# Scores of a banded attention: two heads of a pair in the two row halves of TensorE instead of one product over zero-filled keys

## The chip, the cores and the metric

The kernel runs on one core of a Trainium2 chip. The metric is the device time of one execution in microseconds (us). A profile is a recording of one execution on the chip; its times count from the start of its span. The engines are TensorE (PE; its weight loads are shown apart as PEld), VectorE (DVE), ScalarE (ACT), GpSimd (POOL) and SyncE (SP). Each works through its own list of instructions in order and waits for the others at semaphores. TensorE multiplies a stationary operand, loaded as weights, with a moving operand and writes to PSUM, which has eight banks of 512 f32 columns over 128 partitions; the other operands lie in SBUF, also in 128 partitions. [...]

## The reference

One step of a decoder layer: a prompt of 512 tokens and eight single-token samples with caches go through one input projection into a recurrent group and an attention group of heads, then through an output projection, a normalization, a mixture of 32 experts and another normalization. The change touches the attention of the prompt, in blocks of 128 queries, each of which sees the keys of its own block and of the one before:

```python
N_HEADS = 8
N_KV_HEADS = 2
HEAD_DIM = 64
def window_attention_prompt(q, k, v, sinks):
    nb = T // BLOCK                                    # 512 / 128 = 4
    qb = q.reshape(Bn, nb, BLOCK, N_KV_HEADS, Q_PER_KV, HEAD_DIM)
    kb, vb = band(k), band(v)                          # previous block and own block
    s = jnp.einsum('bnqkgd,bnskd->bnkgqs', qb, kb).astype(jnp.float32) * (HEAD_DIM ** -0.5)
    ...
    p = sink_softmax(s, mask, sinks)
    o = jnp.einsum('bnkgqs,bnskd->bnqkgd', p.astype(vb.dtype), vb)
```

All inputs are f32.

## The kernel before

The program is written out by hand, one list for each engine; the order of the work is the order of the code, and every wait is a semaphore with a constant.

The queries lie in `qT`, with 128 partitions and four columns of tiles: tile `p` holds heads 2p and 2p+1, head 2p in partitions 0 to 63, head 2p+1 in partitions 64 to 127. Four heads share a key head, so pair `p` uses key head `p // 2`. The keys lie in `kTz` twice for each key head: copy `half` holds the 64 rows of the key in the partitions of that half and zeros in the other half. GpSimd clears `kTz` early (L535), and ScalarE copies the keys in as they leave the input projection (L755, eight copies).

`scores(b)` (L1477) computes the scores of block `b` (`kn` keys, 128 in block 0 and 256 after it) with one product for each pair: the stationary operand is the pair's 128 x 128 queries, the moving operand both copies of the keys side by side, 2 x `kn` columns. The zeros keep the heads apart. Pair `p` goes to bank `B[p]`, head 2p in its first `kn` columns and head 2p+1 in the next. Each f32 product shows in the trace as two weight loads and two matmuls, here called two passes.

VectorE's `mask_rows(b)` (L1050) reads each head out of PSUM, adds the mask, finds the row maximum (L1059, eight times a block) and hands on the exponent's shift `nb`. ScalarE's `exps(b)` (L775) takes the exponentials. VectorE (L1077, four heads, in `denominators`) and GpSimd (L562, four heads) divide by the sums. TensorE's `weigh(b)` transposes the weights (L1501), ScalarE copies them to `PT` (L794), and TensorE multiplies them with the values (L1510), with the two key heads in two column halves of the array. VectorE stores the result (L1085).

TensorE's list around the scores runs: last part of the input projection; `scores(0)`; four transposes for the samples (L1520, L1522); `scores(1)`; 16 small products of the samples (L1527 with 8 rows and L1528 with 128 rows, in turns), which wait for two copies that VectorE makes after `mask_rows(0)` (L1098, L1099); 16 products of the modulation (L1352), which wait for VectorE's store of the samples' result (L1107); then for each block `scores(b + 2)`, `weigh(b)` and more modulation. `first_lru_part` (L1545) ends the attention at 216.44 us. Behind it follow the output projection, the router and the experts, whose weights SyncE streams in as TensorE's steps release the buffers.

Of the kernel before, what the change touches and what calls it, by code (L numbers as in the profile page):

```python
# [26 lines left out]
P = 128  # L27
D = 1024
KD = D // P
T = 512  # L30
# [10 lines left out]
NH, NKV, HD = 8, 2, 64  # L41
# [25 lines left out]
def build(nc, A, O):  # L67
    ctx = ExitStack()
    with ctx:
# [12 lines left out]
        def row(name, shape, region, off, dt=F32):  # L82
            return place(name, shape, at[region] + off, dt)
# [13 lines left out]
        def late(name, shape, dt=F32):  # L97

            n = 4
            for d in shape[1:]:  # L100
# [55 lines left out]
        cT = row("cT", [P, KD, 32], "r", 96448)  # L156
        mT = row("mT", [P, 2, KD, NC], "r", 97472)
        qT = row("qT", [P, FW, NT], "r", 71744)
        kTz = row("kTz", [P, NKV, 2, T], "r", 57344)
        vtok = row("vtok", [P, TT, P], "r", 65536)  # L160
        kvT = row("kvT", [P, 2, NT], "r", 67584)
        PT = row("PT", [P, 2, NKV, G * P], "r", 80064)
        Pm = [row("P0", [P, NH, 2 * P], "r", 88256), row("P1", [P, NH, 2 * P], "h", 4 * NT * 4),
              row("P2", [P, NH, 2 * P], "r", 49152)]
# [82 lines left out]
        B = [ctx.enter_context(nc.psum_tensor(f"B{i}", [P, 512], F32)) for i in range(8)]  # L247
# [19 lines left out]
        consts, kz_zero = sem("consts"), sem("kz_zero")  # L267
# [203 lines left out]
        def _(pool):  # L471
# [52 lines left out]
            for j in range(KD, 3 * KD - 4):  # L524
                pool.wait_ge(ada_used, j - 3)
                if j == KD:
                    for g, a in enumerate(("w_rg_a", "w_rg_x")):
                        wv = A[a][0].rearrange("(f n) d e -> n d f e", n=2)
                        for n in range(2):
                            pool.dma_start(wrg[64 * n:64 * n + 64, g, :, 64 * n:64 * n + 64], wv[n]).then_inc(wrg_in, 16)  # L530
                pool.dma_start(ada[:, j % 4, :], wa[:, j % KD, (j // KD) * 2048:(j // KD + 1) * 2048]).then_inc(ada2_in[j % 4], 16)  # L531
                if j == 2 * KD:
                    pool.wait_ge(tab_init, 16)
                    pool.wait_ge(cT_ps, 1)
                    pool.memset(kTz[:, :, :, :], 0.0).then_inc(kz_zero, 1)  # L535
                    pool.memset(qz[:, :, :], 0.0).then_inc(kz_zero, 1)
            def late_bias_and_states():

# [124 lines left out]
        def _(act):  # L663
# [67 lines left out]
            for q, f in enumerate(ORDER):  # L731
                b0 = (q % 2) * 2
                if q < K_AT and q % 2 == 0:
                    act.wait_ge(win_ps, 2 * q + 1)
                    if f >= 2:
                        act.wait_ge(xc_ready, f - 1)
                    act.activation(xb[:, f % 2, CW - 1:CW - 1 + HALF], B[b0][:, 0:HALF], ACT.Copy).then_inc(zin_ready, 1)
                    act.wait_ge(win_ps, 2 * q + 2)
                    act.activation(xb[:, f % 2, CW - 1 + HALF:CW - 1 + T], B[b0 + 1][:, 0:T - HALF], ACT.Copy).then_inc(zin_ready, 1)
                    act.activation(xb[:, f % 2, S0 + CW - 1:CONV:CW], B[b0 + 1][:, T - HALF:NT - HALF], ACT.Copy).then_inc(zin_ready, 1)  # L740
                elif q < K_AT:
                    for h, (c0, cn) in enumerate(HALVES):
                        act.wait_ge(win_ps, 2 * q + h + 1)
                        act.activation(qT[:, f - 8, c0:c0 + cn], B[b0 + h][:, 0:cn], ACT.Copy).then_inc(q_ready, 1)
                elif q < GELU_AT:
                    if q == K_AT:
                        act.wait_ge(kz_zero, 2)
                        act.wait_ge(tab_init, 16)
                    for h, (c0, cn) in enumerate(HALVES):
                        act.wait_ge(win_ps, 2 * q + h + 1)  # L750
                        if q == K_AT:
                            cp = min(cn, T - c0)
                            for kv in range(NKV):
                                for half in range(2):
                                    act.activation(kTz[64 * half:64 * half + 64, kv, half, c0:c0 + cp],  # L755
                                                   B[b0 + h][64 * kv:64 * kv + 64, 0:cp], ACT.Copy)
                        act.activation(kvT[:, q - K_AT, c0:c0 + cn], B[b0 + h][:, 0:cn], ACT.Copy).then_inc(kv_ready, 1)
                else:
                    if q == GELU_AT:
                        act.wait_ge(lru_done, FW)  # L760
                    for h, (c0, cn) in enumerate(HALVES):
                        act.wait_ge(win_ps, 2 * q + h + 1)
                        act.activation(gel[:, q - GELU_AT, c0:c0 + cn], B[b0 + h][:, 0:cn], ACT.Gelu_apprx_tanh).then_inc(gelu_ready, 1)
                if 1 <= q <= K_AT:
                    lru_act((q - 1) // 2, (q - 1) % 2)
                if q == GELU_AT + 1:
                    copy_cached_keys()
                if q == GELU_AT + 2:
                    sample_exponentials()
# [112 lines left out]
        def _(dve):  # L882
# [138 lines left out]
            dve.wait_ge(vt_ps, 2)  # L1021
            dve.tensor_copy(tails[:, :, :], B[7][0:20, :].rearrange("p (f d) -> p f d", d=P)).then_inc(vt_ready, 1)

            dve.wait_ge(kz_zero, 2)
            dve.wait_ge(q_ready, 2 * FW)
            for kv in range(NKV):
                for half in range(2):
# [22 lines left out]
            def mask_rows(b):  # L1050

                keys = slice(0, 2 * P) if b else slice(P, 2 * P)
                kn = 2 * P if b else P
                if b >= 3:
                    dve.wait_ge(PT_ps, 2 + 4 * (b - 3))
                for h in range(NH):
                    if h % 2 == 0:
                        dve.wait_ge(S_ps, 4 * b + h // 2 + 1)
                    dve.tensor_tensor_reduce(out=Pm[b % 3][:, h, keys], in0=B[h // 2][:, (h % 2) * kn:(h % 2 + 1) * kn],  # L1059
                                             in1=mask[:, :, :].rearrange("p a k -> p (a k)")[:, keys], scale=1.0, scalar=NEG,  # L1060
                                             op0=ALU.add, op1=ALU.max, accum_out=mx[:, b % 2, h:h + 1]).then_inc(S_masked, 1)
                dve.wait_ge(S_masked, NH * (b + 1))
                link(dve.tensor_tensor(mx[:, b % 2, :], mx[:, b % 2, :], sinks8[:, 1, :], ALU.max))
                dve.tensor_scalar(nb[:, b % 2, :], mx[:, b % 2, :], -SCALE, None, ALU.mult).then_inc(nb_ready, 1)
                dve.wait_ge(nb_ready, 2 * b + 1)
                dve.tensor_tensor(es[:, b % 2, :], sinks8[:, 0, :], nb[:, b % 2, :], ALU.add).then_inc(nb_ready, 1)
# [264 lines left out]
        def _(pe):  # L1331
# [145 lines left out]
            def scores(b):  # L1477

                k0 = max(0, b - 1) * P
                kn = (b + 1) * P - k0  # L1480
                for p in range(NH // 2):
                    if b:
                        pe.wait_ge(S_masked, NH * (b - 1) + 2 * p + 2)
                    pe.matmul(B[p][:, 0:2 * kn], qT[:, p, b * P:(b + 1) * P], kTz[:, p // 2, :, k0:k0 + kn],  # L1484
                              start=True, stop=True).then_inc(S_ps, 1)

            def pt_count(b):
                return 0 if b == 0 else 2 + 4 * (b - 1)
# [245 lines left out]
```

## Time and profile before

| | us |
|---|---|
| median of three runs | 688.15 |
| lowest and highest run | 686.41, 690.07 |
| span of the profiled execution | 683.7 |

The profile's own execution is shown by its span, from its first to its last instruction; the runs' times also hold what lies around the span. In the span TensorE is busy for 543.3 us, VectorE for 230.6, ScalarE for 151.6 and GpSimd for 178.0. The attention of the prompt fills 168.9 to 216.4 us. Times in the rows below are in us from the span's start.

### The profile page before, as it was taken

To read this page: it belongs to the slowest core of one execution; us is meant where nothing else is said; L and a number is where in the kernel's file an instruction comes from. 1 tells how busy PE (TensorE), PEld (TensorE's weight loads), DVE (VectorE), ACT (ScalarE), POOL (GpSimd) and SP (SyncE) were. 2 spreads that over 40 slices of the span, in tenths; PEclk is the share of its full clock that TensorE was granted. 3 is DMA by queue.
4 is the path that set the end of the run, shared out by engine and by line. 5 is a ranking of instruction groups with operands and counts; after the bars stand their busy time and mean duration, and the time that the engine had idled before them with its cause. 6 is when DMAs were issued, how large, how long until landed. Compare 5 with 4: busy or idle time off the path is not lost.

```text
span 683.7 us, 7215 instructions
## 1 busy us (share of the span) xinstructions
PE 543.3 (79%) x2420; PEld 274.8 (40%) x2421; DVE 230.6 (34%) x530; ACT 151.6 (22%) x312; POOL 178.0 (26%) x204
## 2 busy tenths in 40 slices
PE   2639999999988799954049989989999979789470
PEld 1328777787534344313023333333333323233120
DVE  0421444232494477785301111111111101011295
ACT  1211444624565012211011111111111101011021
POOL 4200001000543464364531112112212111111075
PEclk9959999999899899986559999999999989999785
DMA  8991855500846802107649976539999999995611
GB/s 288 387 384 30 271 215 185 184 5 6 299 205 230 309 22 105 61 4 275 278 145 402 424 303 247 202 117 417 420 419 420 420 419 420 417 379 198 251 53 73
DMA packets 46005, 168.98 MB, mean 247 GB/s; under 512 B 13178, under 2 KB 22450, under 8 KB 30590
## 3 DMA queue, kind: packets, MB, share of 16 engines
q1 hardware_dynamic: 36682, 146.48, 54.8%
q0 software_dynamic: 8944, 21.87, 9.0%
q8 instruction: 27, 0.44, 0.3%
q10 hardware_dynamic: 340, 0.09, 0.1%
q14 instruction: 12, 0.10, 0.0%
HBM read 165.18 MB, written 18.32 MB: 268 GB/s over the span
## 4 chain that ended last, share of the span: by engine, by line
PE 57%; DVE 13%; DMA 12%; SPq 8%; issue 5%; ACT 3%; POOL 1%; POOLq 0%; DVEq 0%
PE B L1663 16%; PE B L1415 15%; PE B L1682 7%; DMA wex<-in_w_up 4%; DMA win<-in_w_in 3%; PE B L1579 3%; PE B L1352 3%; SPq L369 3%; SPq L371 2%; SPq L368 2%; PE B L1484 2%; DVE bn L1139 2%; DMA ada<-in_w_ada 2%; DVE yy L1321 1%; PE B L1644 1%
## 5 line engine op out<-in xcount | busy, mean ns | idle before, releaser
L1663 PE MATMUL B<-wex,XT 128*64 128x512 f32 x640 | 152.1, 625 | 18.0 <-DMA wex<-in_w_up 10.0
L1415 PE MATMUL B<-hT,win 128*128 128x256 f32 (+1 forms) x448 | 103.1, 390 | 8.1 <-DMA win<-in_w_in 8.1
L1663 PEld LDWEIGHTS B<-wex,XT 128*64 128x64 f32 x640 | 53.2, 144 | 114.8 <-issue 113.6
L1415 PEld LDWEIGHTS B<-hT,win 128*128 128x128 f32 x448 | 85.6, 193 | 28.2 <-DMA win<-in_w_in 8.6
L1682 PE MATMUL B<-wex,zT 128*64 128x512 f32 x320 | 73.1, 599 | 0.6
L1294 DVE TENSOR_TENSOR z<-silu_g,B 128x256 f32<-128x256 f32 x20 | 8.4, 421 | 162.8 <-ACT silu_g L852 162.8
L621 POOL COPY sidx<-idx_all 128x1 int32 (+1 forms) x20 | 3.6, 181 | 200.7 <-DVE yo L1299 200.7
L1579 PE MATMUL B<-wout,yT 128*128 128x512 f32 x112 | 51.3, 617 | 0.0
L1644 PE MATMUL B<-ident,X 128*128 128x128 f32 x168 | 28.4, 295 | 26.8 <-DMA X<-h_dram,gidx 26.8
L852 ACT ACTIVATE silu_g<-B 128x256 f32<-128x256 f32 x20 | 7.7, 384 | 154.7 <-PE B L1663 154.7
L1299 DVE COPY yo<-B 128x512 f32<-128x512 f32 x20 | 13.8, 692 | 83.1 <-PE B L1682 83.1
L1644 PEld LDWEIGHTS B<-ident,X 128*128 128x128 f32 x168 | 22.7, 196 | 43.1 <-issue 43.1
L1352 PE MATMUL B<-ada,cT 128*32 128x512 f32 x192 | 27.9, 675 | 15.0 <-DMA ada<-in_w_ada 14.1
L1682 PEld LDWEIGHTS B<-wex,zT 128*64 128x64 f32 x320 | 21.2, 136 | 38.6 <-issue 34.3
L1579 PEld LDWEIGHTS B<-wout,yT 128*128 128x128 f32 x112 | 22.0, 199 | 27.3 <-issue 27.3
L531 POOL DMA_DIRECT2D ada<-in_w_ada x12 | 6.5, 546 | 93.4 <-PE B L1352 93.4
L562 POOL TENSOR_SCALAR P<-P,rden 128x256 f32<-128x256 f32 (+1 forms) x16 | 14.4, 912 | 59.3 <-DVE rden L1073 59.3
L612 POOL DMA_INDIRECT X<-h_dram,gidx x23 | 24.0, 1045 | 19.4 <-POOL gidx L610 19.4
L1705 PE MATMUL B<-yy,wdiag 128*128 128x512 f32 (+1 forms) x40 | 19.6, 648 | 10.4 <-DMA yy<-y_dram 10.1
L859 ACT ACTIVATE yo<-B 128x512 f32<-128x512 f32 x20 | 11.9, 597 | 62.2 <-PE B L1682 62.2
L578 POOL TENSOR_TENSOR x_tok<-u,mod 128x1024 f32<-128x1024 f32 (+1 forms) x5 | 16.8, 3365 | 32.5 <-ACT u L822 32.5
L623 POOL DMA_INDIRECT y_dram<-yo,sidx x20 | 20.2, 1012 | 17.3 <-POOL sidx L621 17.3
(320 smaller groups left out, 627.9 us busy)
## 6 DMA issues: line engine op xcount, KB each, us to landing
wex<-in_w_gate SPq DMA_DIRECT2D x32, 1024.0 KB, 16.7
wex<-in_w_up SPq DMA_DIRECT2D x32, 1024.0 KB, 19.4
wex<-in_w_down SPq DMA_DIRECT2D x32, 1024.0 KB, 20.8
ada<-in_w_ada SPq DMA_DIRECT2D x12, 1024.0 KB, 9.6
ada<-in_w_ada POOLq DMA_DIRECT2D x12, 1024.0 KB, 7.0
win<-in_w_in SPq DMA_DIRECT2D x7, 1024.0 KB, 13.1
wout<-in_w_out SPq DMA_DIRECT2D x1, 4096.0 KB, 13.4
yy<-y_dram SPq DMA_DIRECT2D x8, 512.0 KB, 6.7
```

The costliest lines, as they stand in the source:

```text
L369: sp.dma_start(to[:, q, KD * DE:GU], u_).then_inc(got, 16)
L562: pool.tensor_scalar(Pm[b % 3][:, h, keys], Pm[b % 3][:, h, keys], rden[:, b % 2, h:h + 1], None, ALU.mult).then_inc(P_ready, 1)
L578: link(pool.tensor_tensor(x_tok[0:n, t, :], u[0:n, i % 2, :], mod[0:n, 3, :], ALU.mult))
L612: pool.indirect_dma_start(X[:, j, :], None, h_dram[:, :], bass.IndirectOffsetOnAxis(ap=gidx[:, j:j + 1], axis=0), bounds_check=NT - 1, oob ...
L623: pool.indirect_dma_start(y_dram[:, :], bass.IndirectOffsetOnAxis(ap=sidx[:, j:j + 1], axis=0), yo[:, j, :], None, bounds_check=2 * NT - 1 ...
L1352: last = pe.matmul(B[7 if r == 2 else 4][32 * g:32 * g + 32, :], cT[:, k, :], ada[:, j % 4, g * 512:(g + 1) * 512], start=(k == 0), stop=( ...
L1415: last = pe.matmul(B[(q % 2) * 2 + h][:, 0:cn], win[:, n % 3, k, col:col + P], hT[:, k, c0:c0 + cn], start=(k == 0), stop=(k == KD - 1))
L1579: last = pe.matmul(B[2 * g + c][:, :], yT[:, FW * g + f, t * P:(t + 1) * P], wout[:, FW * g + f, c * 512:(c + 1) * 512], start=(f == 0), s ...
L1644: last = pe.transpose(B[half][:, (k % 4) * P:(k % 4 + 1) * P], X[:, j, k::KD], ident[:, :])
L1663: last = pe.matmul(B[2 + j % 2][64 * q:64 * q + 64, :], XT[:, j % 2, k, 64 * q:64 * q + 64], gu[:, :, k, :], start=(k == 0), stop=(k == KD ...
L1682: last = pe.matmul(B[5 + c][64 * q:64 * q + 64, :], zT[:, k, 64 * q:64 * q + 64], wex[pl][:, q, dn:dn + 512], start=(k == 0), stop=(k == 1))
L1705: last = pe.matmul(B[2 * (t % 2) + c][0:n, :], wdiag[0:n, t, e, 0:n], yy[0:n, t, e, c * 512:(c + 1) * 512], start=(e == 0), stop=(e == 1))
```

## The change

Each pair's product becomes two, one for each head, over the 64 partitions of its half. `kT2` holds each key head in both halves, without zeros, so that its clearing goes. The four pairs of a block now share the banks in another way: the first heads go to banks 0 and 1, the second heads to banks 2 and 3, two pairs in each bank. With that two waits are made for two pairs at a time: VectorE's before the masks, and TensorE's for the masks of the block before. GpSimd's `kz_zero` now counts the clearing of `qz` alone, and ScalarE no longer waits for it.

```diff
-        kTz = row("kTz", [P, NKV, 2, T], "r", 57344)
+        kT2 = row("kT2", [P, NKV, T], "r", 57344)
...
-                    pool.memset(kTz[:, :, :, :], 0.0).then_inc(kz_zero, 1)
                     pool.memset(qz[:, :, :], 0.0).then_inc(kz_zero, 1)
...
-                        act.wait_ge(kz_zero, 2)
                         act.wait_ge(tab_init, 16)
...
-                                    act.activation(kTz[64 * half:64 * half + 64, kv, half, c0:c0 + cp],
+                                    act.activation(kT2[64 * half:64 * half + 64, kv, c0:c0 + cp],
                                                    B[b0 + h][64 * kv:64 * kv + 64, 0:cp], ACT.Copy)
...
-            dve.wait_ge(kz_zero, 2)
+            dve.wait_ge(kz_zero, 1)
...
-                    if h % 2 == 0:
-                        dve.wait_ge(S_ps, 4 * b + h // 2 + 1)
-                    dve.tensor_tensor_reduce(out=Pm[b % 3][:, h, keys], in0=B[h // 2][:, (h % 2) * kn:(h % 2 + 1) * kn],
+                    if h % 4 == 0:
+                        dve.wait_ge(S_ps, 4 * b + h // 2 + 2)
+                    dve.tensor_tensor_reduce(out=Pm[b % 3][:, h, keys], in0=B[2 * (h % 2) + h // 4][:, (h // 2 % 2) * kn:(h // 2 % 2 + 1) * kn],
...
                     if b:
-                        pe.wait_ge(S_masked, NH * (b - 1) + 2 * p + 2)
-                    pe.matmul(B[p][:, 0:2 * kn], qT[:, p, b * P:(b + 1) * P], kTz[:, p // 2, :, k0:k0 + kn],
-                              start=True, stop=True).then_inc(S_ps, 1)
+                        pe.wait_ge(S_masked, NH * (b - 1) + 2 * (p | 1) + 2)
+                    for half in range(2):
+                        last = pe.matmul(B[2 * half + p // 2][:, (p % 2) * kn:(p % 2 + 1) * kn], qT[64 * half:64 * half + 64, p, b * P:(b + 1) * P],
+                                         kT2[64 * half:64 * half + 64, p // 2, k0:k0 + kn], start=True, stop=True)
+                    last.then_inc(S_ps, 1)
```

TensorE's list from the scores of block 0 to the first sample product reads before (the numbers behind tile names tell buffers apart, B0 to B7 are the banks, 128x512 is the output's shape):

```order
L1484 MATMUL B0<-kTz_96,qT_95 128x256 [waits gelu_ready]
L1484 MATMUL B1<-kTz_96,qT_95 128x256
L1484 MATMUL B2<-kTz_96,qT_95 128x256
L1484 MATMUL B3<-kTz_96,qT_95 128x256
L1520 MATMUL B6<-ident_116,ps_72 128x128 [waits sP_ready]
L1520 MATMUL B6<-ident_116,ps_72 128x128
L1522 MATMUL B7<-ident_116,pnm_76 8x128 x2
L1484 MATMUL B0<-kTz_96,qT_95 128x512 [waits S_masked]
L1484 MATMUL B1<-kTz_96,qT_95 128x512 [waits S_masked]
L1484 MATMUL B2<-kTz_96,qT_95 128x512 [waits S_masked]
L1484 MATMUL B3<-kTz_96,qT_95 128x512 [waits S_masked]
L1527 MATMUL B5<-pnd_75,knv_77 128x32 [waits sPT_ready]
```

And from the same transposes on after the change:

```order
L1520 MATMUL B6<-ident_116,ps_72 128x128 [waits sP_ready]
L1520 MATMUL B6<-ident_116,ps_72 128x128
L1522 MATMUL B7<-ident_116,pnm_76 8x128 x2
L1483 MATMUL B0<-kT2_96,qT_95 128x256 [waits S_masked]
L1483 MATMUL B2<-kT2_96,qT_95 128x256
L1483 MATMUL B0<-kT2_96,qT_95 128x256 [waits S_masked]
L1483 MATMUL B2<-kT2_96,qT_95 128x256
L1483 MATMUL B1<-kT2_96,qT_95 128x256 [waits S_masked]
L1483 MATMUL B3<-kT2_96,qT_95 128x256
L1483 MATMUL B1<-kT2_96,qT_95 128x256 [waits S_masked]
L1483 MATMUL B3<-kT2_96,qT_95 128x256
L1527 MATMUL B5<-pnd_75,knv_77 128x32 [waits sPT_ready]
```

Four products of a block have become eight with half the columns, in banks 0, 2, 0, 2, 1, 3, 1, 3; nothing else on TensorE has moved.

VectorE's list before, from the two copies for the samples into the masks of block 1 (the row with `mx` alone reads the maximum out):

```order
L1098 COPY psT_73<-B6 128x256 [waits sPT_ps]
L1099 COPY pnd_75<-B7 8x256
L1059 ISA P1_101,mx_132<-B0,mask_117 128x256 [waits S_ps]
L1059 ISA mx_132 128x1
L1059 ISA P1_101,mx_132<-B0,mask_117 128x256
L1059 ISA mx_132 128x1
L1059 ISA P1_101,mx_132<-B1,mask_117 128x256 [waits S_ps]
L1059 ISA mx_132 128x1
L1059 ISA P1_101,mx_132<-B1,mask_117 128x256
L1059 ISA mx_132 128x1
L1059 ISA P1_101,mx_132<-B2,mask_117 128x256 [waits S_ps]
```

And after the change:

```order
L1096 COPY psT_73<-B6 128x256 [waits sPT_ps]
L1097 COPY pnd_75<-B7 8x256
L1057 ISA P1_101,mx_132<-B0,mask_117 128x256 [waits S_ps]
L1057 ISA mx_132 128x1
L1057 ISA P1_101,mx_132<-B2,mask_117 128x256
L1057 ISA mx_132 128x1
L1057 ISA P1_101,mx_132<-B0,mask_117 128x256
L1057 ISA mx_132 128x1
L1057 ISA P1_101,mx_132<-B2,mask_117 128x256
L1057 ISA mx_132 128x1
L1057 ISA P1_101,mx_132<-B1,mask_117 128x256 [waits S_ps]
```

The wait for the scores stands before every fourth head instead of every second, and the heads come from banks 0 and 2 in turns.

## Rows read from the trace of the kernel before

**Rows 1.** Chain of waits, 168.9 to 181.4 us: start, length (us), work.
```profile
168.93 1.97 PE B L1484 x8
...
171.33 3.44 PE B L1484 x8
174.76 0.34 PE B L1527 x2
...
178.46 0.56 PE B L1528 x2
...
181.28 0.96 issue
```

**Rows 2.** Chain of waits, 181 to 217 us.
```profile
182.24 5.09 PE B L1352 x32
187.33 3.63 PE B L1484 x8
...
193.66 1.85 PE B L1352 x16
...
216.44 0.63 PE B L1545
```

**Rows 3.** Timeline, VectorE's masks and copies, and TensorE's block 2: start, length.
```profile
169.64 0.29 DVE L1059 CUSTOM_DVE_ANT_0 P<-B,mask 128x128 f32<-128x128 f32 x1
...
171.15 0.28 DVE L1059 CUSTOM_DVE_ANT_0 P<-B,mask 128x128 f32<-128x128 f32 x1
...
172.30 0.40 DVE L1099 COPY pnd<-B 8x256 f32<-8x256 f32 x1
...
187.26 3.70 PE L1484 MATMUL B<-kTz,qT 128*128 128x512 f32 x8
...
188.43 0.42 DVE L1059 CUSTOM_DVE_ANT_0 P<-B,mask 128x256 f32<-128x256 f32 x1 [6.29 <-PE B L1484]
...
191.35 0.42 DVE L1059 CUSTOM_DVE_ANT_0 P<-B,mask 128x256 f32<-128x256 f32 x1
...
198.58 0.42 DVE L1059 CUSTOM_DVE_ANT_0 P<-B,mask 128x256 f32<-128x256 f32 x1
...
198.93 0.42 DVE L1059 CUSTOM_DVE_ANT_0 P<-B,mask 128x256 f32<-128x256 f32 x1
```

**Rows 4.** Timeline, copies of block 2 and transposes of block 3; idle and releaser in brackets.
```profile
206.67 1.09 ACT L794 ACTIVATE PT<-B 128x512 f32<-128x512 f32 x2 [0.46 <-PE B L1501]
...
212.58 0.86 PEld L1501 LDWEIGHTS B<-ident,P 128*128 128x128 f32 x8 [0.55 <-POOL P L562]
212.61 1.06 PE L1501 MATMUL B<-ident,P 128*128 128x128 f32 x8 [0.34 <-ACT PT L794]
```

**Rows 5.** Stages: busy time by engine, granted clock, DMA share, GB/s.
```profile
450.00:461.00 11.00, 10.69 (x54) 4.56 (x52) 1.02 (x2) 1.36 (x3) 1.55 (x3) 1.00 0.43 161
461.00:500.00 39.00, 37.55 (x182) 14.81 (x180) 5.15 (x9) 5.88 (x12) 7.31 (x12) 1.00 1.01 418
```

**Rows 6.** Timeline, GpSimd's clearing and ScalarE's key copies.
```profile
103.72 1.82 POOL L535 MEMSET kTz<- 128x2048 f32 x1
...
112.32 0.54 POOL L531 DMA_DIRECT2D ada<-in_w_ada  x1 [6.53 <-PE B L1352]
...
124.89 1.55 ACT L755 ACTIVATE kTz<-B 64x256 f32<-64x256 f32 x4 [3.08 <-PE B L1415]
```

**Rows 7.** Timeline, weight loads and value products of TensorE.
```profile
174.69 0.29 PEld L1527 LDWEIGHTS B<-pnd,knv 8*128 8x128 f32 x2 [0.76 <-issue]
...
175.03 0.30 PEld L1528 LDWEIGHTS B<-psT,vc 128*128 128x128 f32 x2
...
202.25 1.94 PE L1510 MATMUL B<-PT,vtok 128*64 128x512 f32 x8 [0.83 <-ACT PT L794]
```

**Rows 8.** Stages around the samples; granted clock behind the engines.
```profile
174.70:178.30 3.60, 3.60 (x23) 3.19 (x22) 2.73 (x15) 3.60 (x19) 1.40 (x3) 1.00 1.03 419
178.40:185.20 6.80, 5.84 (x27) 3.39 (x30) 0.73 (x4) 1.99 (x9) 6.33 (x13) 0.50 0.57 210
```

## Prediction

> **What bounds the kernel now.** The page gives the profiled execution a span of 683.7 us. The runs have a median of 688.15 us, 4.45 us more. The profile shows nothing outside the span, so I leave that difference as it is, make the sum inside the span and take it off the median.
>
> The view that matters is the chain of waits over the attention, 168.9 to 216.4 us. It has two parts.
>
> In the first [rows 1] TensorE is on the chain without a break: scores of block 0 (8 passes, 1.97 us), four small transposes, scores of block 1 (8 passes, 3.44 us), then the 16 small products of the samples (L1527, L1528), 0.33 us each and from 178.46 on 0.56 us. They end at 181.28; the 0.96 us behind them is VectorE's copy of their result, for which TensorE waits. So whatever shortens the scores of block 1 brings the samples forward, as long as VectorE has delivered what those wait for.
>
> In the second [rows 2] the chain still runs over TensorE (modulation 5.09 us, scores of block 2 and of block 3 3.63 us each, transposes, value products), but ScalarE's copies of the transposed weights stand between, and VectorE and GpSimd run close behind. The reader should look at how close: VectorE begins the masks of block 3 at 198.58 with no idle time printed, straight after its previous work [rows 3]. ScalarE stood idle only 0.46 us before the copies of block 2, and a weight load of block 3 waited 0.55 us for GpSimd [rows 4].
>
> What comes after 216.44 hangs on that end. The one stage that could swallow a gain is the stream of expert weights. Its DMA share is 0.43 before 461 us and 1.01 after [rows 5]: it had room before it filled up and was fed as TensorE released buffers, so it starts earlier when TensorE does. I carry the gain to the end undiminished.
>
> **The change part by part.**
>
> *Clearing and copies.* The memset of 1.82 us goes. GpSimd's next DMA issue, at 112.32, had waited 6.53 us for TensorE, and ScalarE's first copy of the keys, at 124.89, 3.08 us for TensorE [rows 6]. That cover hides it: 0 us, and 1.8 us if it were gone. The eight key copies keep their size, and VectorE's wait counts one memset instead of two.
>
> *The products.* In blocks 1 to 3 four products of two passes each become eight products of two passes with half the columns. A pass of 512 columns takes 0.43 us (3.44 us for eight [rows 1]), so one of 256 columns takes 0.215. Sixteen of them last 3.44 us in turn and 1.72 us if the two row halves work side by side. No row shows two row halves. The nearest one shows two column halves: eight passes of 512 columns in 1.94 us, 0.24 us each [rows 7]. I take side by side, and keep both ends.
>
> There are also 16 weight loads where there were 8. Eight loads of 128 columns back to back last 0.86 us, 0.107 us each [rows 4], and two loads of 8 rows take 0.29 us where two of 128 rows take 0.30 [rows 7], so half the rows save nothing. Sixteen loads need 1.72 us: just as long as the products. In block 0, whose passes have only 128 columns, loads therefore set the pace, 1.72 us, as long as its eight passes of 0.215 us before. The ends: 0.86 us if the loads of both halves also overlap, and 2.1 us at 0.133 us a load, which is what the eight products of those loads took in the mean (1.06 us [rows 4]).
>
> [...]
>
> *Changes of the array's division.* The sample products alternate between 8 and 128 rows and take 0.335 us each [rows 1]; their two loads need 0.215. I price one change at 0.12 us. The transposes between blocks 0 and 1 now have one on either side, 0.24 us. [...]
>
> *The waits.* VectorE now waits for two head pairs at a time, and TensorE for four masked heads. Behind VectorE's first mask stand seven more masks and the two copies that the sample products wait for.
>
> *Sum, part one.* Two pairs of block 0 are done after 0.86 us where one took 0.43. The first mask moves from 169.64 to 170.07, the copies end at 173.13 instead of 172.70 [rows 3]. TensorE starts block 1 at 171.33 + 0.24 = 171.57 and ends at 173.29. Its second half needs all eight heads, masked by 171.43 + 0.43 = 171.86, before its turn at 172.43. So the sample products start at 173.3 instead of 174.76: **1.5 us**. VectorE's copies are late next, 0.2 us behind. With overlapping loads TensorE is done sooner and the copies decide: 1.9. At 0.133 us a load: 0.6.
>
> *Sum, part two.* Two pairs side by side need the 0.86 us of one pair before, so the masks of block 2 begin as long after their scores as now (188.43). Now TensorE spaces them until 191.77. Then they run at VectorE's own spacing of 0.35 us [rows 3]: 7 × 0.35 + 0.42 = 2.87, end 191.30, 0.47 us earlier. VectorE is busy from there to the masks of block 3, so these, ScalarE's exponentials behind them and GpSimd's scaling move by 0.47 and no more. TensorE gains 1.7 us in each of blocks 2 and 3, 3.4 in all, and must wait for them: ScalarE can start the copies of block 2 0.47 us earlier plus the 0.46 it stood idle, 0.93. If GpSimd ends last in block 3, 0.47 is left. I take **0.8 us**, nearer the upper end, since the product row there names ScalarE [rows 4]. The other 2.6 us of TensorE's gain become waits.
>
> *The clock.* From 178.40 to 185.20 TensorE had a granted clock of 0.50 (1.2 GHz), after 3.6 us of the small sample products at full clock (2.4 GHz) [rows 8]. I leave that stretch as long as it was. Its price: the 16 products would take 5.4 us at full clock and 9.0 at half, against 6.5; modulation 3.7 at full (32 passes at the pace of the 16 in 1.85 us) against 5.09. So 2.5 us less at one end, 2.4 more at the other.
>
> **Sum: 1.5 + 0.8 = 2.3 us. 688.15 − 2.3 = 685.85 us.** The span would be 681.4.
>
> **Rivals.**
> A, *the clock stays up* through the samples and modulation, because they come sooner after the scores: 2.3 + 2.5 = 4.8 us, 683.3 us. For it: full clock lasted 3.6 us into the sample products, and 1.5 us sooner brings most of them inside. Against it: the dense stretch ahead is shorter too.
>
> B, *no gain is left*. Either the clock falls with the first sample product, 2.3 − 2.4: 688.2 us. Or the halves run in turn: block 1 then ends at 171.57 + 3.44 = 175.0, 0.25 us later than now, and the last four masks of block 2 wait for all four pairs: from 187.26 on 3.44, then the 0.31 us that lie between a pair's end and its mask now, then 1.47, end 192.48 instead of 191.77. ScalarE's 0.46 hides most of these 0.7: +0.5 us, 688.65. For it: row halves are not in the trace. Against it: column halves are.
>
> C, *slower*: every step from one row half to the other costs what a change between 8 and 128 rows costs. That is 8 × 0.12 = 0.96 us a block on top of running in turn. In part one block 0 and block 1 both pay, 0.25 + 1.92 = 2.2 us; in part two each block is 4.4 instead of 3.63 us, 1.5 us for both. Together +3.7, 691.85 us. It decides from 0.12 us a step on. Against it: eight steps between column halves in 1.94 us leave no room for such a price.
>
> **How the numbers follow.** My forecast gets 0.45, A 0.18, B 0.29 (clock 0.14, in turn 0.15), C 0.08. The likeliest is 685.8 us, its own range 685.3 (part one 1.9, part two 0.93) to 687.1 (0.6 and 0.47). Over all cases the range reaches from below A to above B, with some allowance for the runs of before, which lie between 686.41 and 690.07: 682.7 to 689.2; C and the tails are left out. A difference of 0.5%, 3.44 us, is about what a measurement of this kernel can tell from no change. Below 684.71 lie most of A and a little of the forecast: 0.21. Above 691.59 lies about half of C and little else: 0.06. The rest, 0.73, is within.
>
> **What would show it.** Scores of blocks 1 to 3 at 1.7 to 2.1 us each instead of 3.6, with passes of the two halves overlapping; in turn, they stay at 3.4. Loads in block 0 about 0.107 us apart. VectorE's first mask near 170.1. The first sample product at 173.3, and VectorE's copies ending just ahead of it. Masks of block 2 0.35 us apart, without gaps. Then new waits on TensorE in blocks 1 and 2: for ScalarE's copies and for VectorE's and GpSimd's scaling, 2.6 us in sum. End of the attention near 214.1 if what lies before it is unchanged. I am wrong if the score blocks don't shrink, if the sample products start after 174, or if the stretch at 1.2 GHz differs from 6.8 us by more than 2.

## The result: slower, and the profile after

The changed kernel takes **692.06 us in the median (691.38 to 693.91) against 687.28 before (686.3 to 690.07): ratio 1.0077, 95% interval 1.0047 to 1.0107**. I had forecast 685.8 and a range of 682.7 to 689.2. The time lies outside it, on the other side. Each ratio, here and below, leaves out runs over 1.5% above the fastest of the same kernel.

The profiled execution has a span of 689.8 us against 683.7. Three places tell where the 6.1 us are; each differs from what I had summed.

**The scores do what the change says.** TensorE's loads and products, and VectorE's masks and copies (start, length, in brackets the idle time and who ended it):

```profile
168.80 1.16 PE L1483 MATMUL B<-kT,qT 64*128 64x128 f32 x16 [0.57 <-ACT gel L761]
168.77 1.00 PEld L1483 LDWEIGHTS B<-kT,qT 64*128 64x128 f32 x16 [0.96 <-ACT gel L761]
170.54 2.00 PE L1483 MATMUL B<-kT,qT 64*128 64x256 f32 x16
172.65 0.29 PEld L1527 LDWEIGHTS B<-pnd,knv 8*128 8x128 f32 x2 [0.51 <-DVE pnd L1097]
187.91 0.42 DVE L1057 CUSTOM_DVE_ANT_0 P<-B,mask 128x256 f32<-128x256 f32 x1 [7.13 <-PE B L1483]
197.57 0.43 DVE L1057 CUSTOM_DVE_ANT_0 P<-B,mask 128x256 f32<-128x256 f32 x1
```

The 16 half products of block 1 last 2.00 us where eight whole ones took 3.44 [rows 1]. The sample products start at 172.65 instead of 174.69 [rows 7]: 2.0 us gained, 1.9 of them counted from the start of block 0, and VectorE's copies are what they wait for. Block 3's masks start 1.0 us earlier than before [rows 3].

**The attention gives it back.** The chain of waits from the samples to the end of the attention:

```profile
179.91 0.97 issue
180.88 5.92 PE B L1350 x32
186.80 1.09 PE B L1483 x8
...
205.82 1.79 PE B L1501 x8
...
208.38 3.68 PE B L1510 x8
...
217.64 3.63 PE B L1545 x8
...
224.28 3.75 DVE yT L1123 x4
```

The lead of 2.0 us is 0.5 when block 2's scores start (186.80; 187.33 before, [rows 2]), and at the end of the attention the changed kernel is 1.2 us *behind* (217.64 against 216.44). The busy times of the stages, with the granted clock third from the end, say why (the traces give TensorE's granted clock as a share of full speed, 1.00 or 0.50 and no other value in all fourteen; the 2.4 and 1.2 GHz of the prediction and the expectations stand for these two, and no run shows a frequency):

```profile
172.70:175.10 2.40, 2.40 (x15) 2.11 (x15) 2.40 (x15) 2.39 (x13) 0.00 (x0) 1.00 1.03 415
175.50:185.20 9.70, 8.73 (x40) 5.06 (x44) 2.51 (x13) 4.76 (x21) 8.01 (x15) 0.50 0.78 288
206.20:212.60 6.40, 5.62 (x18) 2.46 (x17) 2.88 (x9) 1.19 (x2) 3.81 (x4) 0.50 0.46 116
```

TensorE's granted clock falls to 0.50 3 us earlier than before and stays there for about 10.2 us instead of 6.8 [rows 8]. From 206 on it falls a second time, where the kernel before ran at 1.00: eight value products last 3.68 us there, 1.94 before [rows 7].

**The experts lose the rest.** This stage holds no changed line. The first expert step starts at 351.79, 1.07 us *ahead* of before: VectorE's four scalings behind the attention, last row of the chain above, take 3.75 us, and the same four took 5.97 before (e6 and e8 below go into that):

```profile
223.07 5.97 DVE yT L1125 x4
```

Here are TensorE's expert products before, then after, step by step:

```profile
352.86 8.57 PE L1663 MATMUL B<-wex,XT 128*64 128x512 f32 x32 [0.73 <-ACT XT L846]
366.82 8.14 PE L1663 MATMUL B<-wex,XT 128*64 128x512 f32 x32
380.36 7.54 PE L1663 MATMUL B<-wex,XT 128*64 128x512 f32 x32
395.58 8.78 PE L1663 MATMUL B<-wex,XT 128*64 128x512 f32 x32 [2.13 <-issue]
```

```profile
351.79 9.25 PE L1663 MATMUL B<-wex,XT 128*64 128x512 f32 x32 [0.73 <-ACT XT L844]
369.66 8.78 PE L1663 MATMUL B<-wex,XT 128*64 128x512 f32 x32 [3.05 <-issue]
386.79 8.78 PE L1663 MATMUL B<-wex,XT 128*64 128x512 f32 x32 [2.79 <-issue]
400.96 7.04 PE L1663 MATMUL B<-wex,XT 128*64 128x512 f32 x32
```

The second and third step now wait 3.05 and 2.79 us for nothing that the profile names ("issue"). The list of waits from 340 to 530 us gives these waits' sum, their number and the longest, before and then after:

```profile
PE B L1663 <- issue: 4.8, 4, 2.1
```

```profile
PE B L1663 <- issue: 9.7, 6, 3.1
```

That is 4.9 us more, and by the thirteenth step (517.67 against 512.71) the lead of 1.07 us has become a lag of 4.96. Some of the rest is the clock: behind the first of these waits the granted clock is 0.50 from 369.8 to 373.3, behind the second from 386.9 to 390.3, and the products last 8.78 us instead of 7.04. The last 1.1 us of the span come in behind the last step, in TensorE's products for the output, before and after:

```profile
641.99 15.98 PE L1705 MATMUL B<-yy,wdiag 128*128 128x512 f32 x32 [10.12 <-DMA yy<-y_dram]
```

```profile
646.98 17.04 PE L1705 MATMUL B<-yy,wdiag 128*128 128x512 f32 x32 [10.16 <-DMA yy<-y_dram]
```

The granted clock is 0.50 in the first 6.2 us of them, in the first 4.0 before.

### The profile page after: what moved, and what is told of

Its sections match the earlier page's. It is cut to its first block, busy times and chain, and to the rows that moved or that the text cites. A ratio compares the mean times of both kernels' runs of the same rounds, so it can differ in the third digit from the quotient of the medians.

```text
span 689.8 us, 7278 instructions
## 1 busy us (share of the span) xinstructions
PE 543.6 (79%) x2452; PEld 275.1 (40%) x2453; DVE 228.7 (33%) x530; ACT 151.7 (22%) x312; POOL 177.4 (26%) x203
## 4 chain that ended last, share of the span: by engine, by line
PE 53%; DVE 15%; DMA 11%; SPq 10%; issue 5%; ACT 3%; POOL 1%; POOLq 0%; DVEq 0%
PE B L1663 15%; PE B L1413 15%; PE B L1682 7%; SPq L369 4%; DMA wex<-in_w_up 4%; PE B L1579 3%; DMA win<-in_w_in 3%; SPq L371 3%; PE B L1350 3%; SPq L368 2%; DMA ada<-in_w_ada 2%; DVE bn L1137 2%; DVE yy L1319 1%; PE B L1644 1%; PE B L1425 1%
## 5 line engine op out<-in xcount | busy, mean ns | idle before, releaser
L1292 DVE TENSOR_TENSOR z<-silu_g,B 128x256 f32<-128x256 f32 x20 | 8.4, 421 | 168.9 <-ACT silu_g L850 168.9
L1705 PE MATMUL B<-yy,wdiag 128*128 128x512 f32 (+1 forms) x40 | 21.5, 702 | 10.4 <-DMA yy<-y_dram 10.2
```

The source lines that it names most:

```text
L1705: last = pe.matmul(B[2 * (t % 2) + c][0:n, :], wdiag[0:n, t, e, 0:n], yy[0:n, t, e, c * 512:(c + 1) * 512], start=(e == 0), stop=(e == 1))
```

## The experiments

"Aligned" means that the instructions of the expert steps stand 256 places later in TensorE's list than in the kernel before. Ratios are to the kernel before, run beside each.

### Is it the place of the code? (e1 to e4)

The page's row of busy times counts TensorE's products and loads, before and after:

```profile
PE 543.3 (79%) x2420; PEld 274.8 (40%) x2421; DVE 230.6 (34%) x530; ACT 151.6 (22%) x312; POOL 178.0 (26%) x204
```

```profile
PE 543.6 (79%) x2452; PEld 275.1 (40%) x2453; DVE 228.7 (33%) x530; ACT 151.7 (22%) x312; POOL 177.4 (26%) x203
```

That is 32 of each, 64 instructions more, all ahead of the experts. e1 adds as many to the kernel before:

```diff
+            for _ in range(128):          # e1, on the kernel before: 64 instructions
+                pe.wait_ge(lgT_ready, 2)
             pe.wait_ge(steps_ready, 1)
             pe.wait_ge(X_in[0], 16)
```

e2, e3 and e4 put 384, 128 and 256 such waits into the changed kernel. The traces show how many instructions these are: TensorE has 114 EVENT_SEMAPHORE records in the kernel before and in the changed kernel, 178 in e1, 306 in e2, 178 in e3 and 242 in e4, so two waits make one instruction. Ahead of the first transpose of the experts' stage TensorE has 2476 instruction records in the kernel before and 2540 both in the changed kernel and in e1: there the experts' code stands at the same place. In e2, e3 and e4 it is 2732, 2604 and 2668.

> The kernel before, with 128 waits on an event long past (64 instructions in TensorE's program, since two such waits share one) just ahead of the experts, where TensorE stands idle 26.8 us for the gathered rows. The experts' instructions then stand at the very place that they have in the changed kernel, and nothing else differs from before. Theory 1, place of the code: the changed kernel lost its time in the first expert steps because its 64 additional instructions moved them. Then this run shows the changed kernel's waits of about 3.05 and 2.79 us ahead of the second and third step, and a time of 692 to 694 us. Theory 2, arrival: those waits come from when TensorE, the weights or the clock get there in the changed kernel. Then this run is as before, 686.5 to 688.

> The changed kernel with 384 such waits (192 instructions) at the same place, so that the experts' code stands 256 instructions later than in the kernel before. Theory 1: if instructions are brought in by blocks of 256, the expert steps are spaced as before (one wait of about 2.1 us ahead of the fourth step, none ahead of the second and third) and only the lead of 1.07 us that the changed kernel has at the experts' start is left: 686 to 687 us. If the block has another size, the waits stand elsewhere and the time is open. Theory 2: 692 us as the changed kernel.

> The changed kernel with 128 such waits (64 instructions) at the same place. Theory 1: the waits ahead of the expert steps lie at other steps than in the changed kernel, and the time differs from 692 by 1 us or more in either direction. Theory 2: 692 us.

> The changed kernel with 256 such waits (128 instructions) at the same place. Theory 1: again another set of waits ahead of the expert steps, and a time that differs from that of the changed kernel or of the run with 64 instructions by 1 us or more. Theory 2: 692 us.

| kernel | code stands later by | median us | ratio (95% interval) |
|---|---|---|---|
| changed kernel | 64 | 692.06 | 1.0077 (1.0047 to 1.0107) |
| e1, before + 64 | 64 | 692.12 | 1.0074 (1.0047 to 1.0100) |
| e2, changed + 192 | 256 | 685.11 | 0.9990 (0.9962 to 1.0018) |
| e3, changed + 64 | 128 | 691.97 | 1.0074 (1.0047 to 1.0101) |
| e4, changed + 128 | 192 | 688.42 | 1.0037 (1.0019 to 1.0055) |

The kernel before, with nothing but its expert code moved, is as slow as the changed kernel. Its waits stand at the same steps (e1's second and third step, then e2's second, third and fourth, in part):

```profile
370.85 10.07 PE L1663 MATMUL B<-wex,XT 128*64 128x512 f32 x32 [3.46 <-issue]
389.44 8.78 PE L1663 MATMUL B<-wex,XT 128*64 128x512 f32 x32 [2.96 <-issue]
```

```profile
371.94 5.36 PE L1663 MATMUL B<-wex,XT 128*64 128x512 f32 x22 [0.43 <-issue]
382.70 7.56 PE L1663 MATMUL B<-wex,XT 128*64 128x512 f32 x32
397.98 2.37 PE L1663 MATMUL B<-wex,XT 128*64 128x512 f32 x10 [2.15 <-issue]
```

In e2 the large wait is back ahead of the fourth step, as before, and the loss is gone. Theory 1 is shown, theory 2 is out. e3 alone would not have told them apart: theory 1 had expected a time 1 us or more off 692 and waits at other steps, and e3 takes 691.97, with waits ahead of the second and third step as in the changed kernel (2.88 and 2.97 us). Only its third wait moved, from the fifth step to the ninth, 5.47 us. Extra waits as such cost nothing that can be measured: e2 has the most of them, 384, and takes 685.11 us.

*What* TensorE waits for stands in the traces, among the DMA packets. The page names a queue for instructions (packets, MB, share of 16 engines), the same before and after:

```profile
q8 instruction: 27, 0.44, 0.3%
```

Each packet has 16384 bytes. In the changed kernel one starts at 366.96 and one at 384.00, each about 1.0 us long; the waits ahead of the second and third step run from 366.61 to 369.66 and from 384.00 to 386.79. In the kernel before one starts at 392.82, and the wait ahead of the fourth step runs from 393.45 to 395.58. All fourteen profiled executions together have 32 "issue" waits of 1.5 us or more ahead of an expert step up to 530 us. Every one has such a packet; 31 of these start within 0.9 us of the wait's start, and 31 of the waits end 0.6 to 2.0 us after the packet's end. From this I infer that TensorE waits for its next instructions. That the queue is TensorE's is inferred too: it names no engine, but its packets stand at TensorE's waits and move with them. A packet alone costs nothing: the kernel before has 12 of them between 340 and 530 us and two such waits. One packet doesn't explain the whole of the two longest waits, 5.47 us in e3 and 4.88 in e4.

Each expert step branches over the code of two other weight sets. The waits stand at the steps of the kernel before again when the code has moved by 256 instructions (e2), and the packets have one size, 16384 bytes. How many instructions a packet holds, and whether the branches make the waits, no run shows.

### Does the clock follow the work that was taken away? (e5, e7, e12)

```diff
-                    for half in range(2):
+                    for half in (0, 1) * (2 if b else 1):        # e5, aligned; e12: b >= 2, on e6
```

```diff
+            pe.wait_ge(m_ready, 2)
             for b in range(NS):                                  # e7, aligned
+                if b % 2 == 0:
+                    modulation([2 * KD + b // 2])
                 pe.matmul(B[5][:, 32 * b:32 * b + 32], knv[:, 1, :], ...
...
-            pe.wait_ge(m_ready, 2)
-            pe.wait_ge(sO_stored, 2)
             for b in range(TT):
-                if b < 3:
+                if 1 <= b < 3:
                     modulation(...)
                 ...
+                if b == 0:
+                    pe.wait_ge(sO_stored, 2)
                 weigh(b)
```

> The changed kernel with the experts' code 256 instructions later than before (as in e2), and with every score product of blocks 1 to 3 issued twice, so that TensorE has as much to do in the scores as before. Theory 3, the clock follows the work taken away: with the work back, a score block of 1 to 3 lasts about 4 us, the samples start at about 174.8 when block 0 starts at 168.9, the 1.2 GHz stretch there has 6.8 us again and no second one comes at 206 to 213 (the changed kernel had 10.2 and 6.9). The attention ends 0.8 us earlier than before, counted from the start of block 0: 46.6 us after it against 47.4 before and 48.8 in the changed kernel. Time 684 to 686. Theory 4, the stretches come by chance of the execution and not from the work: a stretch at 206 appears in this run as often as without the second issue, and the time is that of e2 plus the 2 us that block 1 lasts longer, 687.

> The changed kernel aligned as in e2, with the 16 sample products and the modulation's four chunks behind them (32 passes of 512 columns) in turns: a chunk ahead of every four sample products, and the wait for VectorE's copy of the samples behind them all. No work is added or taken away. Theory 3, the clock falls because the sample products alone occupy TensorE too little: it stays at 2.4 GHz from 172.6 on, both together take about 9 us instead of 14, and scores of block 2 start 4 to 5 us earlier, at about 182. What arrives at the end is less, since VectorE and GpSimd are next: 682 to 684. If the clock falls anyway, scores of block 2 start at 185 to 186 and the time is 685.

> e6 (row halves, aligned, GpSimd's products later) with the score products of blocks 2 and 3 alone issued twice, where TensorE waits for others anyway. Theory 3: the second 1.2 GHz stretch, which stood at 206 to 213 in three of five executions with row halves and in none of the four with the full amount of score work, doesn't come, while the samples keep their early start of 3.85 us after block 0. The attention then ends 44.7 to 46.2 us after block 0 starts (47.4 before, 48.6 in e6), and the time is 678 to 680 against 680.3 of e6. Theory 4: the second issue changes nothing but the load, a stretch at 206 comes or not as before, and an end later than 46.5 is as likely as not.

Times from the start of block 0's scores in each profiled execution (stretches at a granted clock of 0.50 up to the end of the attention, within 0.3 us):

| kernel | samples start | stretches at 0.50 | block 2 starts | attention ends | from there to the transposes |
|---|---|---|---|---|---|
| before | 5.76 | 6.8 | 18.33 | 47.44 | 14.44 |
| e1 | 5.77 | 6.8 | 18.41 | 47.51 | 14.37 |
| e8 | 5.77 | 6.8 | 18.40 | 47.50 | 10.07 |
| changed | 3.85 | 10.2 and 6.8 | 17.93 | 48.77 | 12.23 |
| e3 | 3.85 | 10.2 and 6.8 | 17.97 | 48.76 | 12.19 |
| e6 | 3.85 | 10.2 and 6.8 | 17.87 | 48.58 | 10.07 |
| e2 | 3.85 | 10.2 | 18.07 | 46.13 | 16.13 |
| e4 | 3.85 | 6.8 | 16.64 | 44.69 | 15.55 |
| e5, twice | 5.40 | 6.8 | 17.98 | 47.43 | 15.73 |
| e12, twice in 2 and 3 | 3.85 | 10.2 | 17.97 | 47.42 | 10.07 |
| e7, mixed | 4.85 | 6.8 | 13.51 | 42.83 | 16.15 |

The three executions without row halves agree within 0.1 us. The five with them run the same attention and differ by 4 us, by the clock alone. e4 is what I forecast: the stretch as long as before, no second one, and 2.75 us gained by the end where my sum said 2.3. The mean of the five ends is 47.39: on the average of these executions no gain is left at the end of the attention.

e5 (687.67 us, ratio 1.0011, 0.9980 to 1.0042) has the work back and the old clock, but not the 0.8 us that I expected at the end; its time is nearer to theory 4's 687 than to the 684 to 686 of theory 3. e12 (679.03, 0.9868, 0.9821 to 0.9914, beside e6 at 0.9885) has no second stretch, as expected, but ends at 47.42 and not at 44.7 to 46.2. The long first stretch alone would have left 46.0, as e2 shows (46.13). The second issue was not free: from block 2's start to the end e12 has 29.45 us, e2 28.06. So the second stretch came in three of five executions with row halves and in none of five with the full score work in blocks 2 and 3. That points to theory 3 without excluding chance.

The mean granted clock of every run, profiled or not, is on record, and it does more. It is a mean over the whole execution, so it doesn't tell where the clock was lost.

| kernel | runs | median of the mean clock | lowest, highest |
|---|---|---|---|
| before, beside e1 to e12 | 72 | 0.903 | 0.894, 0.907 |
| e1, before + 64 | 8 | 0.902 | 0.898, 0.904 |
| changed kernel, e2, e3, e4 | 36 | 0.893 | 0.884, 0.902 |
| e5, scores twice | 12 | 0.903 | 0.894, 0.903 |
| e7, mixed | 12 | 0.901 | 0.895, 0.909 |
| e6, row halves, GpSimd later | 6 | 0.900 | 0.895, 0.911 |
| e12, as e6, twice in 2 and 3 | 6 | 0.902 | 0.900, 0.908 |
| e8, before, GpSimd later | 6 | 0.905 | 0.902, 0.906 |

Of the 36 runs in the third row 30 lie below 0.898; of the 72 of the kernel before 7 do, of e5's 12 one. e1 has the experts' waits of the changed kernel and keeps the clock of before, so these waits aren't the reason. With the score work back the clock is back. So the lower clock goes with the work taken away and is hardly chance, against theory 4. e5 is no faster than e2 all the same (1.0011 against 0.9990): what the clock gives, the doubled work takes.

e7 adds and removes no work, and it too has most of the clock back. Samples and modulation end 4.4 us earlier than in the changed kernel. About 1 us of that is the wait for VectorE's copy, 0.97 us of idle time, which now stands behind block 2's scores; for the rest the clock stays at 1.00 until 181.0, 0.7 us before these scores:

```profile
172.00:181.00 9.00, 8.92 (x62) 5.00 (x62) 4.67 (x26) 7.68 (x35) 4.50 (x8) 1.00 1.03 418
181.00:187.80 6.80, 6.43 (x28) 4.73 (x27) 4.28 (x25) 0.93 (x2) 4.74 (x10) 0.50 1.02 384
```

So the stretch isn't gone, it falls later. e7 takes 683.01 us (0.9937, 0.9907 to 0.9968), within the 682 to 684 that I had expected.

### Where a gain of the attention goes next (e6, e8)

```diff
+            pool.wait_ge(yg_ready, 2 * FW)
             pool.wait_ge(mod_in, 16 * 5)
             for rows_, n, got in ((mod, P, None), (smod, NS, smod_in)):
```

> The changed kernel aligned as in e2, with one more wait on GpSimd: its three products of 1024 columns (line 570 to 572) start only when VectorE has scaled the attention's outputs. Theory 5, a shared way into the memory: VectorE's four scalings of 128x520 (0.48 us each alone) were held up to 2.6 us each while those products ran, and so gave back what TensorE had gained by the attention's end. Then the four last 1.9 us instead of 3.75 to 7.35, the first transposes behind them come 14.4 - 4 = 10 to 11 us after the end of the attention in place of 12.2 to 16.1, and the time falls from 685 to 681.5 to 683. Rival: they are slow for another reason, the four last as long as ever, and the time stays at 685.

> The kernel before, with the same wait on GpSimd as in e6 and nothing else; TensorE's code is where it was. Theory 5: VectorE's four scalings last 1.9 us instead of 5.97, and the time falls by 3 to 4 us to 682. Against e6 it tells what the row halves are worth when neither the code's place nor GpSimd's products hide it: if my prediction's 2.3 us is right but for the clock, e6 is 1 to 2.3 us below this run; if the clock takes it all, both are the same.

The chain in e7 behind its attention, and then VectorE and GpSimd in e8:

```profile
217.34 0.43 DVE rs L1121
217.77 7.68 DVE yT L1123 x4
225.45 1.72 DVE rs L1125
```

```profile
223.04 1.68 DVE L1126 TENSOR_SCALAR yT<-yT,par 128x520 f32<-128x520 f32 x4
224.81 2.35 POOL L572 TENSOR_TENSOR gb<-mod 128x1024 f32<-128x1024 f32 x1 [12.70 <-DVE yT L1126]
```

Four scalings that last 7.68 us beside GpSimd's products last 1.68 us without them, and the way from the end of the attention to the next transposes is 10.07 us in every execution with that wait, 12.2 to 16.1 without. The later GpSimd's products fall onto the scalings, the more of a gain they take: in the changed kernel they start 4.89 us ahead of the scalings and the way is 12.23 us, in e7 they start 0.25 us ahead and it is 16.15. In the traces a scaling alone lasts 0.48 us (e8) and one beside a product of 2.4 up to 2.63 (changed kernel). That the products hold the scalings up is shown; that the two share a way into the memory, as theory 5 has it, was my assumption and no run shows it.

e8, the kernel before with this one wait, takes 678.42 us (0.9874, 0.9834 to 0.9915). That is more than I expected, and the scalings' 4.4 us are not all of it: TensorE had stood idle for them, and in the kernel before a stretch at 0.50 followed, from 229.6 to 236.4, that e8 doesn't have. TensorE's next 48 products, before and in e8:

```profile
231.51 23.21 PE L1579 MATMUL B<-wout,yT 128*128 128x512 f32 x48
```

```profile
226.87 20.77 PE L1580 MATMUL B<-wout,yT 128*128 128x512 f32 x48
```

They give another 2.4 us. e6, the same with row halves, takes 680.32 (0.9885, 0.9838 to 0.9932), a little less than the 681.5 to 683 that I had expected. With the code aligned and GpSimd's products out of the way, the row halves gain nothing that can be measured; the two intervals are each about 3 us wide to either side, so a gain of 2.3 us could hide in them.

### Everything together (e9 to e11)

e9 is e7 with e6's wait, e10 the same two edits on the kernel before, e11 is e9 with the expert code 32 places earlier (2732, 2477 and 2700 instruction records of TensorE ahead of the experts, against 2476 before).

> The changed kernel aligned as in e2, with the samples mixed into the modulation (e7) and GpSimd's products behind VectorE's scalings (e6). In e7 the samples and the modulation ended 5.1 us earlier than in the changed kernel, but VectorE's scalings took 7.8 us; in e6 they took 1.7. Both together: first transposes behind the scalings at about 222 where before had 230.8, time 676 to 678. Rival: the waits for the expert weights, which stand at the same transfers in all runs, swallow what goes beyond e8: 678 to 680.

> The kernel before with the same two edits (its code for the experts stands one instruction later than before). Its scores are still whole passes on zero-filled keys. If the row halves gain what my prediction summed once the clock no longer falls in the samples, this run is 1.5 to 2.5 us above e9; if VectorE and GpSimd set the pace of blocks 2 and 3 in both, the two are within 0.5 us.

> e9 with 32 instructions fewer ahead of the experts, so their code stands 224 later than in the kernel before instead of 256. Theory 1: only the waits ahead of the expert steps differ from e9, in place and size; where they fall can't be told ahead, the time is within 4 us of e9 in either direction, and the attention is as in e9. If the place of the code has no part in it, the time is that of e9.

e9 takes 679.37 us (0.9856, 0.9798 to 0.9913), e10 678.27 (0.9861, 0.9814 to 0.9908), e11 678.53 (0.9871, 0.9825 to 0.9916). All three beat both kernels, but e8 with GpSimd's wait alone has 0.9874: what the mixing adds to it can't be measured. Nor can the row halves be told from whole passes, so neither of my two outcomes for e10 is shown. The four runs behind e9's ratio reach from 671.51 to 680.03, with a median of 676.8, which doesn't part my 676 to 678 from the rival's 678 to 680. Its profiled run shows what an undisturbed clock would give:

```profile
170.00:182.20 12.20, 12.09 (x89) 7.11 (x86) 7.31 (x46) 10.42 (x39) 4.83 (x9) 1.00 0.97 377
182.20:210.20 28.00, 21.91 (x149) 11.54 (x148) 22.44 (x79) 15.76 (x48) 16.34 (x21) 1.00 0.55 191
```

There the attention ends 41.25 us after block 0 starts. In e10's profiled execution, with the same mixing, the clock stood at 0.50 from about 180.7 to 194.4, the longest such stretch in the attention of any profiled execution, and the attention ended after 50.43. So mixing doesn't keep the clock up by itself, and the clock of single executions moves the end by more than the change does. In e11 the attention is as in e9 but for 3.4 us at the lower clock, and the waits moved (2.12, 1.93 and 2.23 us ahead of the third, fourth and eighth step; in e9 2.09 and 1.64 ahead of the fourth and eighth), without a change of the time that can be told.

## Why the prediction was wrong

- *The products*: right. Halves side by side, 2.00 us a block; 1.72 was the sum, 2.1 the end.
- *The loads*: near the lower end (0.86). 16 loads in 1.00 us, 0.0625 each, instead of 0.107.
- *Changes of the array's division*: no price between row halves, 16 passes in turns in 2.00 us; rival C's mechanism did not appear, though its time (691.85) is near the result.
- *Part one*: right in kind. Counted from block 0 it is 1.9 us instead of 1.5, with VectorE's copies deciding, as my upper case (1.9) had it.
- *Part two*: the new waits sum to 2.0 us (TensorE's waits for ScalarE's copies in the transposes grew from 1.0 to 2.2, for VectorE's scaling from nothing to 0.8), I had said 2.6. In e4 block 2 starts 1.7 us earlier than before, and 1.06 more are gained from there to the end of the attention, where I had taken 0.8.
- *The clock*, "I leave that stretch as long as it was": **failed**. It became 10.2 us, beyond the 2 us that I had allowed, and a second one came. I had a rival for an early fall, at the first sample product, but no reason in it that ties the clock to the work removed: less to do on TensorE, the same small products. The mean clock of the runs shows the tie, in the median 0.893 against 0.903. Where the stretch stayed as long as I had said, in e4, the attention gained 2.75 us.
- *"I carry the gain to the end undiminished"*: **the step that failed most**. I looked for what could swallow or add to it in the transfers of the expert weights alone, and had no term for the place of the code. 64 more instructions on TensorE cost 4.9 us of waits in the expert steps, beside 16 KB packets of the instruction queue; these steps make a lead of 1.07 us a lag of 4.96. e1, which has nothing else, is 0.74% slower than before, the changed kernel 0.77%. And a gain of the attention would not have arrived whole either: VectorE's scalings beside GpSimd's products take part of it, by 12.2 to 16.1 us to the transposes against 10.07. In the changed kernel itself, whose attention ended late, they gave 2.2 us back.

What stays open: why a given execution gets one, two or no stretches at 0.50 in the attention; why the longest waits for instructions outlast a packet; and what the waits for two pairs at a time, which came with the row halves, cost by themselves.

## What to carry to other kernels

A change that adds or removes instructions ahead of a loop moves the loop's code, which was worth from 0 to 0.8% here; before judging the change, time the kernel before with nothing but that displacement. Work taken from TensorE went with a lower clock here, in the median 0.893 against 0.903: compare the granted clock of all runs, before and after, and not of one profile each. Behind a saved microsecond look for VectorE and GpSimd instructions that overlap, as the scalings of 0.48 us that lasted up to 2.63 here: one wait was worth 1.3% of the kernel before (e8).

## What I had not expected of the hardware

- Where the expert steps' instructions stand is worth from 0 to 0.8% of the kernel: 685.1 us at a displacement of 256, 692.0 at 128, 688.4 at 192, for the same work. The waits coincide with 16 KB packets in the instruction queue.
- Loads of the two row halves overlap: 16 in a row take 0.0625 us each, where loads over all 128 rows take 0.107. In the trace of the changed kernel two of them start 0.036 us apart and last 0.188 us each.
- The same attention lasts 44.69 to 48.77 us from execution to execution, by the granted clock, and over many runs the kernel with less to multiply has the lower mean clock, in the median 0.893 against 0.903.
